# Third mixer of a hybrid decoder layer: another order of head groups, of gate projections and of tail loads

**Profile.** One profiled execution on the slowest core, in us unless ns is written; L12 is line 12 of the kernel. 1 busy time (PEld: TensorE's weight loads), 2 busy tenths in 40 slices (PEclk: granted clock), 3 DMA queues, 4 the chain that ended last, 5 costly groups with the idle time before them and its releaser, 6 DMA issues. The chain is left out here.

```text
span 1145.3 us, 16812 instructions; the slowest of 8 cores (1126.2 to 1145.3 us)
## 1 busy us (share of the span) xinstructions
PE 1007.9 (88%) x6385; PEld 871.8 (76%) x6385; DVE 516.1 (45%) x872; ACT 446.1 (39%) x857; POOL 277.9 (24%) x374
## 2 busy tenths in 40 slices
PE   6979999999999958897999799889887688789997
PEld 2357888989999847776787678778776688668885
DVE  0383424246424234636565548375745342243333
ACT  2143524335323213755546365545634112213223
POOL 1001323234142003352514242524131100002222
PEclk9879999999999988998979799978898789989999
DMA  8851011030132515323312222222257436899970
GB/s 262 259 144 37 1 61 51 1 110 27 49 111 91 168 44 147 94 72 85 95 54 70 70 74 76 65 83 73 60 153 226 142 93 163 233 312 302 310 241 19
DMA packets 155076, 135.46 MB, mean 118 GB/s; under 512 B 27490, under 2 KB 136546, under 8 KB 154739
## 3 DMA queue, kind: packets, MB, share of 16 engines
q1 hardware_dynamic: 154484, 133.34, 39.9%
q0 software_dynamic: 512, 1.05, 0.4%
HBM read 130.70 MB, written 3.67 MB: 117 GB/s over the span
## 5 line engine op out<-in xcount | busy, mean ns | idle before, releaser
L1400 PE MATMUL bank<-hT_hi,dw_hi 128*128 128x512 f32 (+1 forms) x320 | 132.9, 415 | 16.8 <-POOL dw_lo L1779 15.9
L1400 PE MATMUL bank<-hT_lo,dw_hi 128*128 128x512 f32 (+1 forms) x320 | 123.5, 386 | 0.0
L1400 PE MATMUL bank<-hT_hi,dw_lo 128*128 128x512 f32 (+1 forms) x320 | 123.2, 385 | 0.0
L786 POOL TENSOR_TENSOR ht_lo<-h_rows,ht_hi 128x1024 fp32r<-128x1024 f32 x28 | 71.1, 2539 | 165.9 <-ACT ht_hi L567 165.9
L1779 POOL TENSOR_TENSOR dw_lo<-ring,dw_hi 128x1024 fp32r<-128x1024 f32 x24 | 59.9, 2496 | 154.3 <-ACT dw_hi L1522 154.0
L2004 PE MATMUL bank<-t_raw,aT 128*128 128x256 f32 x416 | 95.6, 384 | 0.0
L2004 PEld LDWEIGHTS bank<-t_raw,aT 128*128 128x128 f32 x416 | 79.5, 193 | 12.7 <-issue 1.9
L1400 PEld LDWEIGHTS bank<-hT_hi,dw_hi 128*128 128x128 f32 x320 | 65.0, 203 | 26.6 <-POOL dw_lo L1779 16.6
L2165 POOL TENSOR_TENSOR tw_lo<-t_raw,tw_hi 128x1024 fp32r<-128x1024 f32 x11 | 27.3, 2478 | 213.0 <-ACT tw_hi L2073 213.0
L407 PE MATMUL bank<-raw,own_t 128*128 128x256 f32 x320 | 74.2, 387 | 1.3 <-DVE o_ml L776 1.3
L401 PE MATMUL bank<-w_hi,hT_hi 128*128 128x256 f32 x256 | 75.1, 293 | 0.0
(11 more groups left out here) (373 smaller groups left out, 2144.8 us busy)
## 6 DMA issues: line engine op xcount, KB each, us to landing
ring<-w_in SPq DMA_DIRECT2D x56, 512.0 KB, 4.6
raw<-w_in SPq DMA_DIRECT2D x24, 1024.0 KB, 6.8
t_raw<-w_ffn_up SPq DMA_DIRECT2D x22, 1024.0 KB, 12.2
mod_raw<-ada_w SPq DMA_DIRECT2D x64, 256.0 KB, 3.0
t_raw<-w_ffn_down SPq DMA_DIRECT2D x11, 1024.0 KB, 10.5
ada_raw<-ada_w SPq DMA_DIRECT2D x8, 1024.0 KB, 18.4
t_raw<-w_out SPq DMA_DIRECT2D x4, 1024.0 KB, 8.8
h_rows<-x SPq DMA_DIRECT2D x7, 512.0 KB, 14.9
```

The source lines that it names most:

```text
L786: step(pool.tensor_tensor(ht[m % 2][1][:], h_rows[:, OWN - 1 - a["s"]], ht[m % 2][0][:].bitcast(F32), ALU.subtract), "ht_lo")
L1400: last = mm(banks[turn_of(n) % 2][:, 0:w], dw[i % SLOTS][wp][:, k], hT[hp][:, k, c0:c0 + w], start=(k == 0 and p == 0), stop=(k == KT - 1 ...
```

**Starting point.**

- time, median of 3 runs: 1153.81 us (1146.16 to 1157.75)
- profiled execution: its own time: 1147.06 us
- profiled execution: span of the slowest core (core 0): 1145.3 us
- spans of the eight cores: 1126.2 to 1145.3 us
- mean granted TensorE clock, by core: 0.917 to 0.934
- PE busy: 1007.9 us (88%)
- VectorE, ScalarE, GpSimd busy: 45%, 39%, 24%

**Task.**

```python
def gdn_mixer(qkv_raw, z, a_raw, b_raw, conv_w, a_log, dt_bias, norm_gain):
    qkv = jax.nn.silu(causal_depthwise_conv(qkv_raw.astype(f32), conv_w.astype(f32)))
    q, k, v = jnp.split(qkv, [GDN_HEADS * GDN_DK, 2 * GDN_HEADS * GDN_DK], axis=-1)
    qc, kc, vc = ...   # l2-normalised q and k, in chunks
    kk = jnp.einsum('bhnid,bhnjd->bhnij', kc, kc)
    a_mat = jnp.where(causal_mask(c, strict=True), beta[..., :, None] * kk * gamma, 0.0)
    t_mat = a_mat + jnp.eye(c, dtype=f32)
    u = lax.linalg.triangular_solve(t_mat, vc * beta[..., None], ...)
    w = lax.linalg.triangular_solve(t_mat, kc * (beta * jnp.exp(cum))[..., None], ...)
    def step(state, inp):
        qd, ke, ww, uu, aq, dl = inp
        v_new = uu - jnp.einsum('bhck,bhkv->bhcv', ww, state)
        o = jnp.einsum('bhck,bhkv->bhcv', qd, state) + jnp.einsum('bhts,bhsv->bhtv', aq, v_new)
        state = state * dl[..., None, None] + jnp.einsum('bhsk,bhsv->bhkv', ke, v_new)
        return state, o
...
y = gates[:, :, 0] * y_gla + gates[:, :, 1] * y_ml + gates[:, :, 2] * y_gdn   # gates: sigmoid of h @ w_in
return (y @ w_out.astype(jnp.float32)).astype(h.dtype)
```

**Patch.** Keys and queries of head h+1 are projected before the values of head h; the indices and waits follow that order. A gate quarter no longer has to come after the last projection. The scheduler's costs and weights are others, and it counts loads of the ring and slower PE work after a pause. The first loads of the tail are put behind the last inverse instead of behind the last projection. No arithmetic is added or removed.

```diff
     qkv = COL["gdn_qkv"]
-    ITEMS = [qkv + o * D + h * P for h in range(GDN_H) for o in (1, 0, 2)]
+    ORIGIN = (1, 0, 2)
 
     ITEM_OF = (0, 0, 1, 2, 2)
+
+    GROUPS = [(h, kvs) for step in range(GDN_H + 1)
+              for h, kvs in ((step, (0, 1)), (step - 1, (2,))) if 0 <= h < GDN_H]
+    ITEM_NO = {(h, kv): n for n, (h, kv) in enumerate((h, kv) for h, kvs in GROUPS for kv in kvs)}
+    ITEMS = [qkv + ORIGIN[kv] * D + h * P for h, kv in ITEM_NO]
+    TURNS = [(h, j) for h, kvs in GROUPS for j in range(5) if ITEM_OF[j] in kvs]
+    LAST_TURN = {ITEM_NO[h, ITEM_OF[j]]: 5 * h + j for h, j in TURNS}
+    WIDE = [(h, kv) for h, kv in ITEM_NO if kv != 1]
...
-    WEIGHT = {"d_p": -0.1, "d_inv": 1.2, "d_blk": 1.2, "d_split": -1.4, "d_mod": -1.9, "d_gate": -1.0,
-              "d_weights": 1.9, "d_a": -0.7, "d_silu": -1.8, "d_norm": 1.7, "d_query": -0.2, "d_conv": 0.4,
-              "d_evac": -0.3, "d_keys": -0.7, "d_ks": -0.1}
+    WEIGHT = {"d_p": -0.2, "d_inv": 1.8, "d_blk": 11.2, "d_split": -5.3, "d_mod": -2.1, "d_gate": -2.4,
+              "d_weights": -0.1, "d_a": -0.3, "d_silu": -1.1, "d_norm": 1.6, "d_query": -0.4, "d_conv": -1.5,
+              "d_evac": 0.4, "d_keys": -0.2, "d_ks": -0.2, "g_exp": -1.0, "d_values": -0.1, "g_fin": -0.4,
+              "d_vn": -0.1, "g_part": 0.4, "d_up": -0.6, "d_rows": -0.2, "d_q": -0.1}
...
             for q in range(4):
                 for k0 in range(0, KT, G_PIECE):
-                    yield "g_part", dict(g=g, q=q, k0=k0), [(PE_, 0.22 * G_PIECE)], [("d_proj", GDN_H - 1)]
+                    yield "g_part", dict(g=g, q=q, k0=k0), [(PE_, 0.22 * G_PIECE)], []
             yield "g_exp", dict(g=g), [(ACT_, 0.6), (DVE_, 0.4)], []
             yield "g_fin", dict(g=g), [(ACT_, 0.6), (DVE_, 0.4), (ACT_, 0.4), (DVE_, 0.9)], []
 
-    def projection(h):
+    def projection(h, kvs):
         for j in range(5):
-            i = 3 * h + ITEM_OF[j]
+            if ITEM_OF[j] not in kvs:
+                continue
+            i, turn = ITEM_NO[h, ITEM_OF[j]], TURNS.index((h, j))
             pieces = PIECES if j != 2 else 2
             for n in range(pieces):
                 after_ = [("d_split", i)]
-                if n == 0:
-                    after_.append(("d_evac", h, j - 2) if j >= 2 else ("d_evac", h - 1, j + 3))
+                if n == 0 and turn >= 2:
+                    after_.append(("d_evac",) + TURNS[turn - 2])
                 yield ("d_proj", dict(h=h, j=j, k0=KT // pieces * n, k1=KT // pieces * (n + 1)),
                        [(PE_, 5.2 / pieces if j != 2 else 1.3)], after_)
 
...
                    [(PE_, 2.2 if LEVELS[v] < BLOCK else 1.2), (DVE_, 2.2 if 2 * LEVELS[v] <= BLOCK else 1.0)], [])
 
-    def ends(h):
-        yield "d_keys", dict(h=h), [(PE_, 1.5), (ACT_, 3.8)], [("d_a", h), ("d_up", h - ER)]
-        yield "d_values", dict(h=h), [(PE_, 1.5), (ACT_, 3.8)], [("d_silu", h, 2)]
-        yield "d_query", dict(h=h), [(PE_, 0.6), (ACT_, 0.3), (DVE_, 0.4), (ACT_, 0.5), (DVE_, 0.4)], []
+    def ends(step):
+        if step < GDN_H:
+            h = step
+            yield "d_keys", dict(h=h), [(PE_, 1.5), (ACT_, 3.8)], [("d_a", h), ("d_up", h - ER)]
+            yield "d_query", dict(h=h), [(PE_, 0.6), (ACT_, 0.3), (DVE_, 0.4), (ACT_, 0.5), (DVE_, 0.4)], []
+        if step:
+            h = step - 1
+            yield "d_values", dict(h=h), [(PE_, 1.5), (ACT_, 3.8)], [("d_silu", h, 2)]
...
     def recurrence(h):
         for c in range(NT):
-            yield "d_ks", dict(h=h, c=c), [(PE_, 0.3), (DVE_, 0.43)], [("d_q", h), ("d_query", h)] if c == 0 else []
+            yield "d_ks", dict(h=h, c=c), [(PE_, 0.3), (DVE_, 0.43)], [("d_q", h), ("d_values", h)] if c == 0 else []
...
         ready = [0.0] * len(queue)
-        order, readers = [], []
+        order, readers, used, loads, slow = [], [], [], 0.0, 0.0
...
                 weight = WEIGHT.get(name, 0)
                 begin = max([ready[n], free[stages[0][0]]] + [over.get(k, 0.0) for k in after_])
+                new_unit = name == "d_split" or (name == "g_part" and a["k0"] == 0)
+                landed = max(loads, used[-RING] if len(used) >= RING else 0.0) + UNIT_LOAD + UNIT_LATENCY
+                if new_unit and used:
+                    begin = max(begin, landed)
                 if best is None or begin + weight < best[0] - 0.01:
                     best = (begin + weight, begin, n)
...
             for m, (eng, cost) in enumerate(stages):
-                t = max(t, free[eng]) + cost
+                begin = max(t, free[eng])
+                if eng == PE_:
+                    if begin - free[eng] > PAUSE:
+                        slow = begin + SLOW
+                    if begin < slow:
+                        cost = min(2 * cost, cost + (slow - begin) / 2)
+                t = begin + cost
                 free[eng] = t
                 t += lag[stages[m + 1][0] if m + 1 < len(stages) else PE_]
+            if name == "d_split" or (name == "g_part" and a["k0"] == 0):
+                loads = max(loads, used[-RING] if len(used) >= RING else 0.0) + UNIT_LOAD
+                used.append(t)
+            elif name == "g_part":
+                used[-1] = t
...
+    UNIT_LOAD, UNIT_LATENCY = 1.7, 2.9
+    PAUSE, SLOW = 1.3, 6.0
 
     N_MOD = 8 * KT
     LOAD = 4.0
     d_plan = [("d_split", dict(i=0))] + interleave(
-        [parity(recurrence, 0), parity(recurrence, 1), parity(system, 0), parity(system, 1), every(ends),
-         every(convolution), every(projection), list(gating_units()), list(modulation())])
+        [parity(recurrence, 0), parity(recurrence, 1), parity(system, 0), parity(system, 1),
+         [op for step in range(GDN_H + 1) for op in ends(step)],
+         [op for h, kvs in GROUPS for op in convolution(h, kvs)],
+         [op for h, kvs in GROUPS for op in projection(h, kvs)], list(gating_units()), list(modulation())])
...
         elif op == "d_norm":
             pe.wait_ge(sem("d_sq"), h + 1)
-            if h:
+            if h >= 2:
+                pe.wait_ge(sem("v_beta"), 2 * (h - 2) + 1)
+            elif h:
                 pe.wait_ge(sem("a_q"), h)
...
-                if b and h:
-                    pe.wait_ge(sem("v_beta"), 2 * h)
+                if b and h >= 2:
+                    pe.wait_ge(sem("v_beta"), 2 * (h - 2) + 2)
+                elif b and h:
+                    pe.wait_ge(sem("k_end"), 2 * h)
                 for c in range(4):
...
         elif op in ("d_keys", "d_values"):
             src = k_f[:, h % KR] if op == "d_keys" else v_f[:]
             if op == "d_values":
-                pe.wait_ge(sem("d_silu"), 3 * h + 3)
+                pe.wait_ge(sem("d_silu"), CONV_NO[h, 2] + 1)
             for b in range(2):
-                pe.wait_ge(sem("kk_read" if op == "d_keys" else "k_end"), 2 * h + b + 1)
+                if op == "d_keys":
+                    pe.wait_ge(sem("kk_read"), 2 * h + b + 1)
+                elif h == GDN_H - 1:
+                    pe.wait_ge(sem("v_beta"), 2 * (h - 1) + b + 1)
+                elif b:
+                    pe.wait_ge(sem("k_end"), 2 * (h + 1) + 2)
+                else:
+                    pe.wait_ge(sem("a_q"), h + 2)
...
         elif op == "d_query":
-            pe.wait_ge(sem("v_beta"), 2 * h + 1)
+            pe.wait_ge(sem("k_end"), 2 * h + 1)
...
-            if j == 3:
-                act.wait_ge(sem("d_conv"), 3 * h + 1)
-            elif h and j in (0, 2):
-                act.wait_ge(sem("d_conv"), 3 * h - j // 2)
+            if j == 2:
+                before = (h - 1, 1)
+            else:
+                before = WIDE[WIDE.index((h, ITEM_OF[j])) - 1]
+            if j in (0, 2, 3) and (h or j == 3):
+                act.wait_ge(sem("d_conv"), CONV_NO[before] + 1)
...
             to = conv_out(h, kv)
             for n in range(1, GDN_TAPS):
                 src = conv_in[:, n:n + S] if kv != 1 else conv_q[:, 1 + n:1 + n + P]
@@ -1816,8 +1863,8 @@
     early_src = [out_v[:, :, j * UW:j * UW + UW] for j in range(4)]
     TAIL_LOADS = 6
 
-    projected = max(n for n, (op, a) in enumerate(d_plan) if op == "d_proj")
-    tail_at = [(op, a["h"], a["c"]) for op, a in d_plan[projected:] if op == "d_vn"][:TAIL_LOADS]
+    inverted = max(n for n, (op, a) in enumerate(d_plan) if op == "d_inv")
+    tail_at = [(op, a["h"], a["c"]) for op, a in d_plan[inverted:] if op == "d_vn"][:TAIL_LOADS]
 
     def load_tail(sp, n):
         if n == 0:
```

More of the change, by code:

```diff
@@ L1182, in _build @@
     PIECES = 8
-    WEIGHT = {"d_p": -0.1, "d_inv": 1.2, "d_blk": 1.2, "d_split": -1.4, "d_mod": -1.9, "d_gate": -1.0,
-              "d_weights": 1.9, "d_a": -0.7, "d_silu": -1.8, "d_norm": 1.7, "d_query": -0.2, "d_conv": 0.4,
-              "d_evac": -0.3, "d_keys": -0.7, "d_ks": -0.1}
+    WEIGHT = {"d_p": -0.2, "d_inv": 1.8, "d_blk": 11.2, "d_split": -5.3, "d_mod": -2.1, "d_gate": -2.4,
+              "d_weights": -0.1, "d_a": -0.3, "d_silu": -1.1, "d_norm": 1.6, "d_query": -0.4, "d_conv": -1.5,
```

(41 more changed lines are left out.)

**Forecast.** The prediction took TensorE to bound the third mixer, idle 87.7 us from 424 to 1000 us. Its terms, -5 - 12 - 22 - 5 + 10 = -34 us, took 1154 us to 1120 us, range 1096 to 1146.

**After the run.** Run time went down by 2.9%.

The changed kernel took 1120.38 us (median of 4 runs) against 1155.78 us for the kernel before beside it: a ratio of 0.9713, 95% interval 0.9659 to 0.9768.

A forecast was written before the change was run, and what follows sets the result against it.

The forecast's parts named there:

- Gate quarters fill idle time: Third mixer, ahead of the last projection: gate matmuls fill idle time, 5 us off first stretch, 12 us off second.
- Later tail loads free the last inverse: Third stretch: tail loads share queues with the last inverse (6.87 us wait); moved later, they help fill about 22 us.
- The clock, 5 us: Around the last inverse's wait: clock rises from 0.71 to 0.86, so 28.2 us of work takes 23.3, giving 5 us.
- Third stretch, 22 us off its idle time: Behind the last projection: later tail loads and last keys projected earlier fill about 22 of 37.2 us idle.
- New waits, since gate groups share banks with projections, 10 us: Third mixer: gate groups share two banks and the ring with the projections, costing 10 us back, an estimate.
- The slower ending that was named: Among projections: 16 of 32 quarters wait 4.6 us for loads, 74 us back, about 1194 us; chance 0.07 slower by over 1%.

**Why the prediction was right on the time, and where its steps were wrong.**

The main cause of the gain, as far as the runs show it, is where the two in-order engines, VectorE and TensorE, reach each head's inverse in their rows. The inverse comes back from GpSimd by way of DRAM, and an engine that reaches it before it is there holds up all that stands behind it. Before the change VectorE stood 53.3 us and TensorE 37.3 us at the inverse, afterwards 29.6 and 7.1 us. With the transposes that take up the inverses of six heads moved 3.0 to 7.5 us of work earlier on VectorE, and nothing else, the changed kernel went from 0.9713 to 1.0206 of before, VectorE's wait to 76.8 us. On a straight line between these two the 53.3 us of before would give 0.996, an estimate. That run shows the part of VectorE, in the direction that loses the gain; that TensorE's own place counts as well is read from the traces (37.3 to 7.1 us), not shown by a run of its own.

**The time.** Forecast were 1120 us and a saving of 34 us; measured were 1120.38 us and 35 us beside the kernel before (33 us by the ratio). The sum was right, its terms mostly weren't: that it came out this close is luck, as the 22 us for the last stretch and the 5 us for the clock missed in opposite directions.

**Gate quarters fill idle time (17 us forecast for the first two stretches, 424 to 560 and 560 to 843 us before): wrong.** This was the step that failed. The prediction took it that idle time ahead of the last projection lacked work to fill it. Only 12 of the 32 quarters moved, none into the long middle stretch. The first stretch, where they went, lost 2.5 us of idle time (23.2 to 20.7) of the 5 that were forecast. With those 12 moved behind the last projection and all else in its place, the kernel took 0.9632 of before (0.9586 to 0.9678). And with the quarters free in the kernel before and nothing else changed it took 1.0508. The middle stretch did lose the 12 us of idle time that were forecast (27.3 to 14.4 us), but by another mechanism: the engines no longer stood at the inverse.

**Later tail loads free the last inverse: wrong about what ends the wait.** The prediction read the 6.87 us that GpSimd waited for the last head's blocks as a collision with the tail's first loads; this is the blocks' way in. They came after 1.15 us of waiting in the changed kernel. With the loads put back to their old place the wait was 1.58 us and the kernel took 0.9632 of before (0.9565 to 0.9699). The new order, which projects the last head's keys ahead of the values of two heads, sent the blocks out before the loads began. The way back did gain by the later loads, 16.30 to 11.72 us of VectorE's wait on one core, which brought no time. That the loads alone made the 6.87 us isn't shown: with the new head order alone, and the loads behind the last inverse, that wait was 4.27 us.

**The clock, 5 us: right in kind, too small.** It was taken from one stretch of 40 us. In fact the middle stretch rose from 0.87 to 0.99 (0.87 to 0.92 and 0.98 to 0.99 over the eight cores), and the same instructions took TensorE 9 to 22 us less in the stage, 13 us in the mean; the idle time that went is 17 us. Waits that went paid twice, by their own length and by the clock behind them, and waits that came back cost twice: with the transposes moved earlier, 47 us more idle time and 16 us more for the same work. The Trainium skill, page "TensorE: Matmul & The Clock Gate", Part 1, says that the throttled state is the default and activity releases it; by that rule the trace agrees: where TensorE hardly waited in the middle of the stage the clock was 0.99 and 1.00, and with the transposes moved and the waits back it was 0.83 and 0.87 there.

**Third stretch, 22 us off its idle time: wrong.** The stretch behind the last projection lost 3 us of idle time, from 37.2 to 34.2, though it is 40 us shorter. It is shorter by work that left it: 22.4 us of gate products now stand in the first stretch, and other work moved into the fuller middle one; the chain of the last head still leaves TensorE waiting, at a clock of 0.80 between 860 and 920 us.

**New waits, since gate groups share banks with projections, 10 us: right.** Projections waited 11.0 us for a gate group's bank to be read, and with the 12 quarters moved behind the last projection that wait was gone.

**The slower ending that was named** (quarters that wait for the ring's loads, 1194 us) did not come in the changed kernel, where TensorE waited 1.7 us for the ring. It came in part with the quarters free in the kernel before and the old scheduler: that kernel took 1207.78 us, and TensorE waited 14.5 us for the ring. Besides, no quarter was left for the last head's chain (busy 53.61 of 85 us, clock 0.62).

**Left out by the prediction: the scheduler's costs and weights.** It treated them as means to fill gaps. The head order alone measured 1.0058 of before, the costs and weights alone 1.0138, free quarters alone 1.0508. Any two of the three were slower than before as well: head order and costs with the quarters kept last 1.0105, free quarters with the new head order 1.0258, with the new costs 1.0621. All three gave 0.9713, and the order made from them still gave 0.9632 when its 12 early quarters were moved last. So the gain belongs to one order of some 850 operations, not to any one idea in the diff. The table sets the runs beside what VectorE and TensorE waited for at the inverse, on the slowest core of each profile. The last column is worked out from the kernels' own orders: the VectorE work, by one table of estimated costs for all kernels and summed over the eight heads, that stands between the end of a head's system matrix and the transpose that takes up its inverse.

| kernel | ratio | VectorE waits, us | TensorE waits, us | work between, us |
|---|---|---|---|---|
| changed | 0.971 | 29.6 | 7.1 | 235 |
| changed, 12 quarters moved last | 0.963 | 24.0 | 6.4 | 232 |
| changed, tail loads back | 0.963 | 35.9 | 11.2 | 235 |
| before | 1 | 53.3 | 37.3 | 147 |
| new head order alone | 1.006 | 59.4 | 37.2 | 141 |
| quarters last, scheduled anew | 1.011 | 64.2 | 20.4 | 196 |
| new costs and weights alone | 1.014 | 53.9 | 29.7 | 197 |
| changed, transposes earlier | 1.021 | 76.8 | 5.3 | 201 |
| free quarters and new head order, old costs | 1.026 | 49.7 | 11.4 | 118 |
| free quarters alone | 1.051 | 50.0 | 26.3 | 125 |
| free quarters and new costs, old head order | 1.062 | 59.4 | 22.1 | 136 |

The three kernels that beat the one before stand 24 to 36 us at the inverse on VectorE, the others about 50 us or more (over all eight cores 20 to 37 us, and 41 to 77). The last column parts them in the same way: those three have 232 us or more of other VectorE work to do while the inverse is on its way, the others 201 or less. Neither figure puts the others in order. The last three, which are the slowest, wait no longer at the inverse than the kernel before does or little longer; in all three the scheduler had used up the quarters ahead of the last head's chain. TensorE's own wait doesn't sort the kernels: the one with the transposes moved has the least.

Open stays why the new costs give a good order only with the new head order and with quarters that are free in the scheduler's input. The inverse's way was raised in the costs as well (6.0 + 18.5 + 8.5 = 33.0 us instead of 4.5 + 16.0 + 6.0 = 26.5 us), which bids the scheduler take it up later, but that was not separated from the weights. Nor was it tried whether a later place of the transposes alone would cure the kernel before.

**What to carry to other kernels.**

Where a fixed order runs across in-order engines, look at what each engine stands at while it waits, and at what stands behind it: a long round trip (here SyncE, DRAM, GpSimd, DRAM) should be taken up by the waiting engine only once it is surely back. Idle shares don't show this, as VectorE was busy less than half of the time and still set TensorE's pace. When a diff hands work to a scheduler, undo a part in the finished order as well as in its input: with all quarters last the kernel measured 1.0105 when it was scheduled anew, and 0.9632 when the 12 early quarters were moved in the finished order.

**What the runs showed of the hardware.**

- How dear a stall of VectorE is to TensorE: with the transposes moved earlier, 47 us more of waiting at the inverse (29.6 to 76.8) made the kernel about 57 us longer (0.9713 to 1.0206 of before), although VectorE was busy less than half of its time. The Trainium skill, page "TensorE: Matmul & The Clock Gate", section "Architectural detail: the array is 16× 32×32, not 1× 128×128", says that VectorE's and ScalarE's queues are strictly first in, first out. The trace agrees: in the kernel with all quarters kept last and scheduled anew, a memset of 0.17 us for another head started at 824.24 us, after the transpose that had waited 14.92 us for its blocks and ended at 822.60 us, and TensorE had waited 17.57 us for it.
- In one execution of the changed kernel two cores of one die had a tail of 168.9 us at a clock of 0.82 while the two others of that die had 150.7 and 151.0 us. In the profile of the kernel before, the same two cores had 149.6 and 148.7 us at 0.96 for the same instructions. From 1000 to 1100 us the clock of the two stood at 0.81 and that of their neighbours at 1.00. What set it isn't shown.
